# Odd layer of a transformer kernel: running sums over key blocks, and a new order of tiles, panel splits and first keys

## The edit

For the second and later key blocks the logarithms of a head are now summed over blocks by VectorE, from the last block down, before their high and low parts are made. `add_up` then takes two blocks per piece and not all later ones; for blocks 1 to 4 the later block's matrix is `keys_under` (the complement of `keys_on`). The tiles of a group go by query pair: two of queries, two of keys, again two and two, then the five of values. Six tiles lead and not ten; each later group's tiles run one head later. The next panel is split behind the logarithms of a head (high part, behind any tile there) and behind the next head's first tile (low part), and not where a panel's first tile is taken. The keys of the first two heads are split together after the fourth tile; those of later heads behind the first slot's tile.

```diff
--- before.py
+++ after.py
...
+ODD_ORDER = ((0, 0), (0, 1), (1, 0), (1, 1), (0, 2), (0, 3), (1, 2), (1, 3)) + tuple((2, m) for m in range(NB2))
...
 def odd_tiles(first):
...
-        for third in range(3):
+        for third, m in ODD_ORDER:
...
-            for m in range(5 if kind == "N" else 4):
-                j, half = (m, 0) if kind == "N" else divmod(m, 2)
-                tiles.append(OddTile(len(tiles), first + 3 * group + third, m == 0, kind if kind == "N" else "QK"[third], group, j, half,
-                                     taken[kind]))
-                taken[kind] += 1
+            j, half = (m, 0) if kind == "N" else divmod(m, 2)
+            tiles.append(OddTile(len(tiles), first + 3 * group + third, kind if kind == "N" else "QK"[third], group, j, half,
+                                 taken[kind]))
+            taken[kind] += 1
...
-    LEAD = 10
+    LEAD = 6
...
-    def tile_in(h, slot):
...
-        if h < 0:
-            at = {(-2, AFTER_SCORE): LEAD, (-1, AFTER_FIRST): LEAD + 1, (-1, AFTER_SCORE): LEAD + 2}.get((h, slot))
-            return None if at is None else tiles[at]
-        group, m = divmod(h, GROUP)
-        order = (AFTER_FIRST, AFTER_MIX, AFTER_SCORE) if m < GROUP - 1 else (AFTER_FIRST, AFTER_REST, AFTER_MIX, AFTER_SCORE)
-        if group + 1 == H // GROUP or slot not in order:
+    PLAN = {(-2, AFTER_SCORE): (6,), (-1, AFTER_SCORE): (7, 8),
+            (0, AFTER_FIRST): (9,), (0, AFTER_REST): (10,), (0, AFTER_MIX): (11,), (0, AFTER_SCORE): (12,)}
+    for group in range(1, H // GROUP):
+        n = PER_GROUP * group
+        for h in range(GROUP * group - 3, GROUP * group + 1):
+            for slot in (AFTER_FIRST, AFTER_REST, AFTER_MIX, AFTER_SCORE):
+                if slot != AFTER_REST or h == GROUP * group - 3:
+                    PLAN[h, slot] = (n,)
+                    n += 1
...
+    def tiles_in(h, slot):
...
+        return [tiles[n] for n in PLAN.get((h, slot), ())]
...
+    def panel_behind(h):
...
+        group, m = divmod(h + 2, GROUP)
+        if m == 3 or not (0, 1) <= (group, m) <= (H // GROUP - 1, 1):
...
-        return tiles[PER_GROUP * (group + 1) + 3 * m + order.index(slot)]
+        return first + 3 * group + 2 + m
...
+    def panel_free(panel):
...
+        return max(tile.n for tile in tiles if tile.panel == panel - 2) + 1
...
+        keys_under = c.sb("stick_keys_under", [P, P], F32R, into=stage)
...
         def bank_of(tile):
...
-            return mixed if tile.n < PER_GROUP and tile.n % 2 else product
+            return mixed if tile.n < PER_GROUP and tile.n % 2 == 0 else product
...
             @block.scalar
             def _(act):
                 def take(tile):
...
-                    if tile.opens and tile.panel > first:
-                        panels.hi(act, tile.panel + 1)
...
+                def panel_high(panel):
+                    act.wait_ge(c.product_ready.sem, COUNT_START + tile_0 + panel_free(panel))
+                    panels.hi(act, panel)
...
                 def key_high(h):
...
-                    act.wait_ge(c.qk_taken.sem, c.qk_taken.at(8 * (h // GROUP) + 4 + 2 * ((h // 2) % 2) + 2))
+                    (keys,) = (tile for tile in tiles if (tile.kind, tile.group, tile.j, tile.half) == ("K", h // GROUP, (h // 2) % 2, 1))
+                    act.wait_ge(c.qk_taken.sem, c.qk_taken.at(keys.taken_before + 1))
...
                 for n in range(LEAD):
...
+                    if n == 3:
+                        key_high(0)
+                        key_high(1)
+                panel_high(first + 2)
                 for h in range(-2, H):
...
-                    key_high(h + 2)
-                    take(tile_in(h, AFTER_FIRST))
+                    take_all(h, AFTER_FIRST)
...
+                        key_high(h + 2)
...
-                    take(tile_in(h, AFTER_REST))
-                    take(tile_in(h, AFTER_MIX))
+                    take_all(h, AFTER_REST)
+                    take_all(h, AFTER_MIX)
...
                     if new < H:
...
                         for part in range(2):
...
-                    take(tile_in(h, AFTER_SCORE))
+                    take_all(h, AFTER_SCORE)
+                    if panel_behind(h) is not None:
+                        panel_high(panel_behind(h))
                     if new < H:
                         for part in range(2):
...
             @block.vector
             def _(dve):
                 def take(tile):
...
-                    if tile.opens and tile.panel > first:
-                        panels.lo(dve, tile.panel + 1)
...
                 def result(h):
...
+                dve.tensor_scalar(keys_under[:], c.from_key_on, 1.0, 8.0, ALU.subtract, ALU.mult).then_inc(c.stick_constants.sem, 1)
...
                 for n in range(LEAD):
...
+                panels.lo(dve, first + 2)
                 for h in range(-2, H):
-                    take(tile_in(h, AFTER_FIRST))
-                    take(tile_in(h, AFTER_REST))
+                    take_all(h, AFTER_FIRST)
+                    if h > -2 and panel_behind(h - 1) is not None:
+                        panels.lo(dve, panel_behind(h - 1))
+                    take_all(h, AFTER_REST)
...
-                    take(tile_in(h, AFTER_MIX))
+                    take_all(h, AFTER_MIX)
...
                     if new < H:
...
-                    take(tile_in(h, AFTER_SCORE))
+                    take_all(h, AFTER_SCORE)
                     if new < H:
                         for part in range(2):
...
-                            dve.scalar_tensor_tensor(out=Stick.of(x, part), in0=Stick.banks(z[new % 2], part), scalar=0.125,
-                                                     in1=Stick.of(x, part), op0=ALU.mult, op1=ALU.max).then_inc(c.plus_made.sem, 1)
+                            done = dve.scalar_tensor_tensor(out=Stick.of(x, part), in0=Stick.banks(z[new % 2], part), scalar=0.125,
+                                                            in1=Stick.of(x, part), op0=ALU.mult, op1=ALU.max)
+                            if part == 0:
+                                done.then_inc(c.plus_made.sem, 1)
+                            else:
+                                chain.step(done)
+                        for t in (3, 2, 1):
+                            to, by = (Stick.stored(b, (t + 1) * P) for b in (t, t + 1))
+                            n = TOK - (t + 1) * P
+                            done = dve.tensor_tensor(x[:, to:to + n], x[:, to:to + n], x[:, by:by + n], ALU.add)
+                            if t > 1:
+                                chain.step(done)
+                            else:
+                                done.then_inc(c.plus_made.sem, 1)
...
                 def low(tile):
...
+                    if tile.kind == "Q" and tile.half == 1:
...
                 for n in range(LEAD):
...
+                    if n == 3:
+                        key_low(0)
+                        key_low(1)
                 for h in range(-2, H):
-                    key_low(h + 2)
-                    for slot in range(4):
-                        low(tile_in(h, slot))
+                    if h >= 0:
+                        key_low(h + 2)
+                    for slot in (AFTER_FIRST, AFTER_REST, AFTER_MIX, AFTER_SCORE):
...
+                            low(tile)
...
                     if new < H:
...
                 def run(tile):
...
-                    if tile.opens:
+                    if last[0] is None or last[0].panel != tile.panel:
...
-                    before = tile.n - (5 if tile.n < LEAD + 2 else 2 if tile.n < PER_GROUP else 1)
+                    before = tile.n - (5 if tile.n <= LEAD else 2 if tile.n < PER_GROUP else 1)
...
                     if h == 0:
...
                     if h == 1:
-                        wait_taken(tiles[7])
-                        wait_taken(tiles[9])
+                        wait_taken(tiles[4])
...
                     for bank in ((0,), (1, 2))[part]:
                         for t, u, n, place in Stick.PIECES[bank]:
...
-                            for by in range(t, NB2):
+                            for by in (t, t + 1):
...
+                                later = keys_under if t else keys_all
...
-                                    done = pe.matmul(out[:, v_0 - u:n], (keys_on if by == t else keys_all)[:],
+                                    done = pe.matmul(out[:, v_0 - u:n], (keys_on if by == t else later)[:],
...
-                pe.wait_ge(c.stick_constants.sem, c.stick_constants.at(5))
+                pe.wait_ge(c.stick_constants.sem, c.stick_constants.at(6))
                 for h in range(-2, H):
...
-                    run(tile_in(h, AFTER_FIRST))
+                    run_all(h, AFTER_FIRST)
...
-                    run(tile_in(h, AFTER_REST))
+                    run_all(h, AFTER_REST)
...
-                    run(tile_in(h, AFTER_MIX))
+                    run_all(h, AFTER_MIX)
...
-                    run(tile_in(h, AFTER_SCORE))
```

(31 more changed lines are left out.)

## What the kernel has to compute

```python
def stick_breaking(q, k, v):
    """Strictly causal stick-breaking attention over 128-query blocks. (B,L,H,d) -> (B,L,H,d)."""
    L = q.shape[1]
    scale = q.shape[-1] ** -0.5
    outs = []
    for i in range(L // BLOCK):
        s, e = i * BLOCK, (i + 1) * BLOCK
        z = jnp.einsum('bqhd,bkhd->bhqk', q[:, s:e], k[:, :e]).astype(jnp.float32) * scale
        mask = (jnp.arange(e)[None, :] < jnp.arange(s, e)[:, None])[None, None]
        log_1m = jnp.where(mask, jax.nn.log_sigmoid(-z), 0.0)
        rest = lax.cumsum(log_1m, axis=3, reverse=True) - log_1m
        a = jnp.where(mask, jnp.exp(jax.nn.log_sigmoid(z) + rest), 0.0)
        outs.append(jnp.einsum('bhqk,bkhd->bqhd', a.astype(v.dtype), v[:, :e]))
    return jnp.concatenate(outs, axis=1)

def odd_mixer(h, w_in, w_out):
    Bsz, L, _ = h.shape
    q, k, v = jnp.split(h @ w_in, 3, axis=-1)
    heads = lambda t: t.reshape(Bsz, L, C_HEADS, C_HEAD_DIM)
    return stick_breaking(heads(q), heads(k), heads(v)).reshape(Bsz, L, C_W) @ w_out
```

## Where the time went without the edit

| | before |
|---|---|
| median of three runs | 2443.65 us (2443.09 to 2565.23) |
| profiled execution: its own time | 2448.16 us |
| profiled execution: span, mean granted clock | 2446.4 us, 0.97 |
| TensorE (PE) busy, whole span | 2311.2 us, 94% |
| VectorE (DVE) / ScalarE (ACT) / GpSimd (POOL) busy | 1087.0 / 992.8 / 654.0 us |
| 1660 to 2000 us: TensorE busy | 322.0 of 340 us |

### Profiler output for the unedited kernel

One profiled execution on the slowest core, in us unless ns is written; L12 is line 12 of the kernel. 1 busy time (PEld: TensorE's weight loads), 2 busy tenths in 40 slices (PEclk: granted clock), 3 DMA queues, 4 the chain that ended last, 5 costly groups with the idle time before them and its releaser, 6 DMA issues. The chain is left out here.

```text
span 2446.4 us, 40135 instructions
## 1 busy us (share of the span) xinstructions
PE 2311.2 (94%) x17128; PEld 2144.9 (88%) x17128; DVE 1087.0 (44%) x1574; ACT 992.8 (41%) x1452; POOL 654.0 (27%) x515
## 2 busy tenths in 40 slices
PE   7998898998999999897999999999999999999999
PEld 6995588986589987796799999999888879999998
DVE  2437624537533215596544424444343334443443
ACT  5327543237634325515533323334554434322332
POOL 1003222102322714336323302322321212320331
PEclk9999999998999999998999999999999989999999
DMA  5323022220022220122133333232111013324322
GB/s 182 117 87 98 3 69 79 87 70 5 1 92 70 70 78 18 53 78 79 36 95 90 85 94 103 77 89 87 35 37 50 18 35 87 87 78 114 95 76 72
DMA packets 235233, 175.94 MB, mean 72 GB/s; under 512 B 7732, under 2 KB 230060, under 8 KB 234544
## 3 DMA queue, kind: packets, MB, share of 16 engines
q1 hardware_dynamic: 235056, 173.37, 23.4%
HBM read 171.20 MB, written 10.09 MB: 74 GB/s over the span
## 5 line engine op out<-in xcount | busy, mean ns | idle before, releaser
L327 DVE TENSOR_TENSOR panel_lo<-panel_raw,panel_hi 128x2048 fp32r<-128x2048 f32 (+2 forms) x150 | 327.2, 2181 | 327.1 <-ACT panel_hi L319 327.1
L319 ACT ACTIVATE panel_hi<-panel_raw 128x2048 fp32r<-128x2048 f32 (+2 forms) x155 | 275.9, 1780 | 398.4 <-PE product L408 259.4
L408 PE MATMUL product<-scaled_hi,panel_hi 128*128 128x264 f32 (+2 forms) x1408 | 285.3, 284 | 2.6 <-PEq L464 1.4
L408 PE MATMUL product<-scaled_lo,panel_hi 128*128 128x264 f32 (+2 forms) x1408 | 284.3, 283 | 0.0
L408 PE MATMUL product<-scaled_hi,panel_lo 128*128 128x264 f32 (+2 forms) x1408 | 282.8, 282 | 0.0
L421 PE MATMUL product_banks<-panel_hi,scaled_hi 128*128 128x256 f32 x912 | 258.5, 283 | 5.4 <-DVE scaled_lo L3722 4.7
L421 PE MATMUL product_banks<-panel_hi,scaled_lo 128*128 128x256 f32 x912 | 257.2, 282 | 0.0
L421 PE MATMUL product_banks<-panel_lo,scaled_hi 128*128 128x256 f32 x912 | 257.1, 282 | 0.0
L408 PEld LDWEIGHTS product<-scaled_hi,panel_hi 128*128 128x128 f32 x1408 | 217.1, 189 | 3.0 <-issue 3.0
L408 PEld LDWEIGHTS product<-scaled_lo,panel_hi 128*128 128x128 f32 x1408 | 218.2, 188 | 0.0
L408 PEld LDWEIGHTS product<-scaled_hi,panel_lo 128*128 128x128 f32 x1408 | 217.6, 189 | 0.0
(11 more groups left out here) (488 smaller groups left out, 5356.8 us busy)
## 6 DMA issues: line engine op xcount, KB each, us to landing
panel_raw<-in_w_in_dram SPq DMA_DIRECT2D x26, 1024.0 KB, 5.2
panel_raw<-in_ffn_w_gate_dram SPq DMA_DIRECT2D x44, 512.0 KB, 4.0
panel_raw<-in_ffn_w_up_dram SPq DMA_DIRECT2D x44, 512.0 KB, 5.3
panel_raw<-in_ffn_w_down_dram SPq DMA_DIRECT2D x32, 704.0 KB, 4.7
panel_raw<-in_even_w_in_dram SPq DMA_DIRECT2D x21, 1024.0 KB, 5.1
panel_raw<-in_odd_w_in_dram SPq DMA_DIRECT2D x12, 1024.0 KB, 5.2
panel_raw<-in_w_out_dram SPq DMA_DIRECT2D x8, 1024.0 KB, 5.2
panel_raw<-in_even_w_out_dram SPq DMA_DIRECT2D x8, 768.0 KB, 5.0
```

Source lines behind the costliest of these rows:

```text
L319: act.activation(c.hi[g % 2][:, 0:used], c.raw[g % 2][:, 0:used], ACT.Copy).then_inc(c.hi_made.sem, 1)
L327: dve.tensor_tensor(c.lo[g % 2][:, 0:used], c.raw[g % 2][:, 0:used], c.hi[g % 2][:, 0:used].bitcast(F32), ALU.subtract).then_inc(c.lo_made ...
L408: done = pe.matmul(to, weight(w, k), a[:, k, u:v], start=(k == 0 and x == 0), stop=(k == chunks - 1 and x == 2))
```

## Measured

Run time went down by 1.5%.

Four runs of the changed kernel have a median of 2409.23 us (2406.64 to 2411.59), and four of the kernel before 2447.09 us. The ratio is 0.9845, with a 95% interval of 0.9831 to 0.9858, so about 38 us less. One of the four before, at 2565.23 us, was a slow run; the other three lie between 2443.09 and 2450.52 us, and a later series of 19 runs of the same kernel has a median of 2448.56 us. The profiled execution took 2409.96 us, with a span of 2408.2 us and a mean granted clock of 0.974.

A forecast was written before the change was run, and what follows sets the result against it. The prediction took TensorE to bound the odd attention stage. It summed 17.6 (sums) + 8 (start) + 4 (tail) - 1.6 (product bank) = 28 us, so 2443.65 - 28 = 2415.7 us, range 2406 to 2429 us.

The forecast's parts named there:

- Work taken from TensorE shortens the steady heads one for one; 17.6 us for the sums: Odd attention stage: TensorE bounds it, so dropping twelve key-sum matmuls per head saves 1.1 us a head, 17.6 us for sixteen.
- price of the matmuls: Key sums on TensorE: 0.25 us for the 272-column pair plus five pairs at 0.17 us, 1.1 us a head.
- Longer waits of the single product bank, 1 to 2 us lost: Single product bank: waits grow longer behind the shorter sums, 1 to 2 us lost, taken as 1.6 us in the sum.
- 8 us at the start, by keys split early: Start of the odd attention stage: first keys split after tile 3 cut k_low waits and lost clock, 8 us gained.
- head 0's sums for their logarithms: Start of the stage: head 0's sums may now wait 1 to 2 us for their logarithms.
- 4 us at the tail: Last heads: one tile more covers the chain, though additions lengthen it and the last head still waits; 4 us gained.
- one more tile over the chain: Last heads: one tile more covers the chain, part of the 4 us gain forecast at the tail.
- The way to slower: Every head: panel splits and additions delay sums 3 us, clock loss adds 2 us; 2494 us, chance 0.03 for over 2% slower.

## Looking back

### Why the prediction gave the time and not the cause

The prediction was 2415.7 us, within 2406 to 2429 us, and 28 us less than before. The time fell within the range, 2409.23 us, 38 us less by the ratio. Its sum was composed otherwise than what the runs show, and two of its steps failed; that the total still fell within the range is partly luck, as their errors had opposite signs. By the table below, the new order alone gave 11.7 us at the start, 9.6 us at the value copies and 9.9 us in the last heads, and the shorter sums on top of it gave 7.3 us, where 8, a loss of 1.6, 4 and 17.6 us were forecast.

**The main cause.** The new order of the work, without the running sums, took 31 us off (2415.38 us, ratio 0.9874); the running sums alone took 3 us off (ratio 0.9987), and on top of the new order 6 to 7 us (2409.23 against 2415.38 us, ratios 0.9845 and 0.9874, whose intervals just touch). The order gains by taking waits off TensorE and, with them, the stretches at the lower clock. The profiled executions, waits and lost clock in us (clock: one less the granted clock, times the length, over stretches of 20 us):

| | before | order alone | the change |
|---|---|---|---|
| waits, start of the stage | 6.6 | 1.9 | 3.5 |
| clock, start | 8.6 | 1.6 | 3.4 |
| waits for the value copies, steady heads | 7.8 | 0 | 1.6 |
| clock, steady heads | 1.8 | 0 | 0 |
| waits, last heads | 2.6 | 1.1 | 4.3 |
| clock, last heads | 8.4 | 0 | 5.2 |
| stage in all | 339.1 | 308.2 | 300.9 |

Between the first two columns the rows above the last fall by 31.2 us, and the stage by 30.9 us.

**"Work taken from TensorE shortens the steady heads one for one; 17.6 us for the sums."** This step failed. Its price of the matmuls was near (1.1 us a head forecast, 1.28 us measured, 20.5 us in all), but TensorE was busy there without being alone on the path: with the sums alone shortened, waits grew by 14.6 us and lost clock by 6.8 us. Even in the new order the stage shrank by only 7.3 us (308.2 to 300.9 us): of the 20.5 us, 6.4 us went back into waits (3.0 to 9.4 us) and 7.0 us into the clock (1.6 to 8.6 us). The chain of bounds, logarithms and splits is longer by the additions, and TensorE reaches its end sooner. The changed kernel's own trace has the full 20.5 us, and 7.6 us of waits and 10.2 us of clock less than before, 38.3 us against the 38.2 us off the stage. That does not make them separate gains; only the kernels with one half each show this.

**"Longer waits of the single product bank, 1 to 2 us lost."** This step failed in its sign. The waits for the value copies fell from 7.8 to 1.6 us, and 1.8 us of lost clock went with them. The prediction did not look at what stood ahead of those copies. Moving the high part of the value panel's split and the key split on ScalarE alone left 5.0 us of them and saved 3 us. Moving VectorE's low part from ahead of the maxima as well, and the high part behind the logarithms in every later group, left none, and that kernel, with the old tiles, lead and sums, ran at 0.9933 of the kernel before, 16 us less. That is about half of the order's 31 us. In one such place, with ScalarE's order alone changed, VectorE stood still for 4.67 us until the panel's high part was there and then made the low part in 2.29 us, while the maxima stood behind both.

**"8 us at the start, by keys split early."** Right in size for the whole change: waits and clock there fell from 15.2 to 6.9 us, 8.3 us, and a wait of 2.6 us of head 0's sums for their logarithms came, where 1 to 2 us was forecast. Splitting the first keys late in the changed kernel cost 15 us. Without the running sums the start gained 11.7 us, so the additions took 3.4 us of it.

**"4 us at the tail."** For the whole change it was mis-sized: 11.0 us of waits and lost clock became 9.5 us, so 1.5 us. The mechanism, one more tile over the chain, was right: without the running sums the waits are 1.1 us and the clock stays full, and moving the last three value tiles from head 12 to head 11 in that kernel cost 12 us, 9.2 us of it in the stage, with two waits of 2.6 us and the clock at 0.83. With the additions the waits there are 4.3 us again. The 5.2 us of clock behind them are less certain: in the changed kernel with its first keys split late, the same last heads waited 2.2 + 3.5 us and the clock stayed full.

**The way to slower** that the prediction named, splits and additions that make every head wait for its sums, did not come: only two heads' sums waited for the end of their chain, 4.8 us together.

What stays open: what kernels with one part changed gain or lose does not add up to the whole, as a wait and a fall of the clock in one place change the next. The table has one execution of each kernel, and its rows of the clock hold what may differ from one execution to the next. The lead of six tiles and the order by query pair were not tried apart from each other.

### What to carry to other kernels

An engine that is busy 94% of the time may still turn nearly all the work that is taken from it into waits: look at what ends its short waits, and move the long instruction (here a split for a later panel) that stands in the queue of a helper engine ahead of the small copy or the chain that the busy engine needs next. Price a wait on TensorE with the clock behind it; here the lost clock cost about as much as the waits (18.8 and 17.0 us before). And test each half of a mixed change alone, as a trace of the whole can be added up to the right total with the wrong causes.

### What the runs showed of the hardware that was not expected

**GpSimd and VectorE hold each other up.** Before, GpSimd's `k_low` took 1311 ns and VectorE's `panel_lo` 2287 ns on average, 1700 to 1960 us:

```profile
L3451 POOL TENSOR_TENSOR k_low<-k,k_twice 64x528 fp32r<-64x528 f32 x14 | 18.4, 1311 | 11.7 <-ACT k_twice L3322 10.7
```

```profile
L327 DVE TENSOR_TENSOR panel_lo<-panel_raw,panel_hi 128x2048 fp32r<-128x2048 f32 x9 | 20.6, 2287 | 24.7 <-ACT panel_hi L319 24.7
```

After, in the same stretch, the means are 2137 and 3259 ns:

```profile
L3495 POOL TENSOR_TENSOR k_low<-k,k_twice 64x528 fp32r<-64x528 f32 x14 | 29.9, 2137 | 1.1
```

```profile
L327 DVE TENSOR_TENSOR panel_lo<-panel_raw,panel_hi 128x2048 fp32r<-128x2048 f32 x10 | 32.6, 3259 | 0.0
```

The timeline after shows them at the same time, behind the next head's first tile:

```profile
1835.57 2.03 POOL L3517 TENSOR_TENSOR plus_lo<-soft,plus_hi 128x864 fp32r<-128x864 f32 x1 [4.84 <-ACT plus_hi L3391]
1835.61 4.14 DVE L327 TENSOR_TENSOR panel_lo<-panel_raw,panel_hi 128x2048 fp32r<-128x2048 f32 x1
...
1837.68 3.27 POOL L3495 TENSOR_TENSOR k_low<-k,k_twice 64x528 fp32r<-64x528 f32 x1
```

`plus_lo` began first and took 2.03 us, as it does before. The split that began under it took 4.14 us, some 1.9 us more than alone, and the keys that began under the split took 3.27 us, some 2.0 us more than alone. Yet no wait for either shows among TensorE's waits in the steady heads. The Trainium skill, Trainium Architecture — The Big Picture, section "What this means for kernel authors", says that VectorE and GpSimd contend for one shared pair of ports, held by one of them at a time; the trace agrees in that the instruction that began first kept its time, and the later one grew by about the overlap (2.0 us for the split, 2.1 us for the keys).

**The clock does not follow single waits.** Before, each wait of 2.6 or 2.7 us for `k_low` was followed by a fall to the lower level. In the kernel with the new order and the old sums a wait of 1.6 us at the start was followed by a stretch at 0.92. With its last three value tiles moved to head 11, the wait of the same length was followed by a stretch at 1.00, and a wait of 2.6 us at 1948.5 us lies in a stretch at 1.00 too:

```profile
1700.00:1720.00 20.00, 18.17 (x146) 17.72 (x146) 8.39 (x9) 12.03 (x18) 7.27 (x3) 1.00 0.16 53
...
1940.00:1960.00 20.00, 15.19 (x103) 12.47 (x101) 9.75 (x11) 12.51 (x17) 8.35 (x4) 1.00 0.00 1
```

In the changed kernel with its first keys split late, waits of 2.2 and 3.5 us, ending at 1960.5 and 1971.9 us, were followed by no fall at all:

```profile
1960.00:1980.00 20.00, 15.74 (x94) 11.86 (x94) 8.05 (x13) 7.28 (x10) 2.21 (x2) 1.00 0.00 1
```

Differences of this kind, up to the 5.2 us of lost clock in the changed kernel's last heads, are thus not by themselves an effect of an edit. The Trainium skill, TensorE: Matmul & The Clock Gate, section "What's actually happening", has the clock at 2.4 GHz for a busy array and at 1.2 GHz for an idle one. The traces agree on the two levels, but the lower one lasts on while the array works: before, right behind the first wait of 2.7 us, TensorE was busy for 3 of 3 us at 0.50.

```profile
1702.00:1705.00 3.00, 3.00 (x15) 2.90 (x13) 0.69 (x1) 0.63 (x1) 0.00 (x0) 0.50 0.00 0
```
